# Loads of x and stores of y moved from SyncE's DMA queue to ScalarE's, in an eight-core decoder layer

### Which function is being tuned?

```python
xp = layer_norm(concat([meta, x_prompt]), ln_in_g, ln_in_b)      # 16 + 2048 rows of 1024 per core
xs = layer_norm(x_sample, ln_in_g, ln_in_b)                      # 16 x 8 rows per core
...
proj = x @ w_in + b_in                                           # 1024 -> 5120: u, conv GLU, gate_a, gate_b
y, h_re, h_im = s5_scan(u, ...)                                  # diagonal complex state-space scan
z = gelu(y); pa = (z * sigmoid(z @ w_glu + b_glu)) @ w_a_out
cv = silu(layer_norm(causal_depthwise_conv(glu, conv_w) + conv_b))
pb = cv @ w_b_out + b_b_out
mix = (gate_a * pa + gate_b * pb) @ w_o + b_o
x = layer_norm(ALPHA * x + mix, ln1_g, ln1_b)
x = layer_norm(ALPHA * x + relu(x @ w_ff1 + b_ff1) ** 2 @ w_ff2 + b_ff2, ln2_g, ln2_b)
```

### Which lines change?

The loads of x and the stores of y are issued by ScalarE's instruction stream. The wait for the slot that a load fills, and the wait for the two copies that a store reads, move with them from SyncE to ScalarE; the wait for the copies stands once, ahead of the store, where SyncE waited after each copy.

```diff
     def do_entry_load(T, n):
...
-        SP.wait(xs_free[sl])
+        ACT.wait(xs_free[sl])
         for (src, r0, r1) in st["src"]:
-            ev_ld = xs_sem[sl].add(nc.sync.dma_start(out=XS[r0:r1, sl, :], in_=src))
+            ev_ld = xs_sem[sl].add(nc.scalar.dma_start(out=XS[r0:r1, sl, :], in_=src))
         T.xs_slot[n] = (sl, ev_ld)
...
     def do_out(T, n, half):
...
         BK.release(b, e)
-        SP.wait(e)
+        T.ev[("yh", half)] = e
         if half == 1:
+            ACT.wait(T.ev[("yh", 0)], e)
             for (dst, r0, r1) in st["dst"]:
-                ev_o = ys_sem[sl].add(nc.sync.dma_start(out=dst, in_=YS[r0:r1, sl, 0:D]))
+                ev_o = ys_sem[sl].add(nc.scalar.dma_start(out=dst, in_=YS[r0:r1, sl, 0:D]))
             ys_free[sl] = ev_o
```

### What did one profiled run look like?

The page is one execution under the profiler, slowest core; times in us unless marked ns, Lnnn a source line. Parts: engine busy times, 40 slices in busy tenths (PEclk is TensorE's granted clock), DMA queues, the critical chain, the costliest instruction groups (busy, mean ns, idle before and its releaser), DMA issues.

```text
span 2270.9 us, 45923 instructions; the slowest of 8 cores (2242.2 to 2270.9 us)
## 1 busy us (share of the span) xinstructions
PE 1492.1 (66%) x18122; PEld 860.5 (38%) x18122; DVE 781.1 (34%) x1439; ACT 843.9 (37%) x1290; POOL 457.7 (20%) x1154
## 2 busy tenths in 40 slices
PE   0047344437755666678898669798658798657495
PEld 0025222323532233345554345554334554334153
DVE  4524044524312224434124434223435223223323
ACT  1134247423312136424225634225633223552323
POOL 4300472000017400000471000273000075000000
PEclk9977676658987788779999769999869899778798
DMA  2455854266367774343656343656356476535141
GB/s 57 117 194 179 243 186 151 111 247 214 109 225 258 266 260 135 119 187 130 195 183 191 116 154 128 207 180 189 120 176 189 162 209 174 146 121 193 63 168 50
DMA packets 98303, 380.42 MB, mean 168 GB/s; under 512 B 19487, under 2 KB 51423, under 8 KB 59533
## 3 DMA queue, kind: packets, MB, share of 16 engines
q1 hardware_dynamic: 97949, 376.22, 50.1%
q0 software_dynamic: 144, 1.28, 0.3%
HBM read 314.82 MB, written 65.36 MB: 167 GB/s over the span
## 4 chain that ended last, share of the span: by engine, by line
PE 38%; DMA 19%; DVE 13%; ACT 12%; issue 12%; SPq 3%; POOL 2%; DVEq 0%; ACTq 0%; POOLq 0%
PE PS L934 25%; DMA STG<-wall 11%; PE PS L963 5%; DMA X4B<-gsc 2%; ACT L1266 2%; ACT WSL L483 2%; PE PS L1168 2%; ACT L1251 2%; DMA yp<-STG 2%; DVE LNA L1232 2%; PE PS L1327 1%; PE PS L1320 1%; DVE MX L1395 1%; DVE TMP L1391 1%; DMA WSL<-wsc 1%
## 5 line engine op out<-in xcount | busy, mean ns | idle before, releaser
L934 PE MATMUL PS<-MX,WSL 128*128 128x440 bf16 (+1 forms) x1600 | 333.1, 370 | 79.0 <-ACT G L1460 25.5
L934 PE MATMUL PS<-G,WSL 128*128 128x440 bf16 (+1 forms) x1280 | 246.6, 356 | 26.3 <-ACT G L1460 19.6
L934 PEld LDWEIGHTS PS<-MX,WSL 128*128 128x128 bf16 x1600 | 162.1, 102 | 242.7 <-issue 121.0
L1460 ACT ACTIVATE G<-PS,VECS 128x440 bf16<-128x440 f32 (+1 forms) x160 | 97.5, 624 | 240.3 <-PE PS L934 240.3
L934 PE MATMUL PS<-XB,WSL 128*128 128x440 bf16 (+1 forms) x640 | 153.6, 402 | 46.5 <-ACT G L1266 46.5
L934 PEld LDWEIGHTS PS<-G,WSL 128*128 128x128 bf16 x1280 | 127.0, 100 | 145.3 <-issue 37.9
L963 PE MATMUL PS<-XB,WSL 128*32 128x110 bf16 (+1 forms) x5120 | 136.9, 280 | 48.1 <-issue 42.6
L483 ACT ACTIVATE WSL<-STG 128x2048 bf16<-128x2048 f32 x34 | 64.9, 1909 | 272.3 <-DMA STG<-wall 272.3
L963 PEld LDWEIGHTS PS<-XB,WSL 128*32 128x32 bf16 x5120 | 127.1, 116 | 58.0 <-issue 57.7
L1464 DVE TENSOR_TENSOR G<-G 128x440 bf16<-128x440 bf16 (+1 forms) x160 | 62.1, 388 | 209.3 <-ACT G L1460 206.5
L1168 PE MATMUL PS<-X4B,WSL 128*32 128x440 bf16 (+1 forms) x1280 | 86.7, 416 | 67.9 <-DMA X4B<-gsc 58.3
(11 more groups left out here) (187 smaller groups left out, 2399.1 us busy)
## 6 DMA issues: line engine op xcount, KB each, us to landing
WSL<-wsc SPq DMA_DIRECT2D x136, 1024.0 KB, 5.6
STG<-wall SPq DMA_DIRECT2D x68, 1024.0 KB, 8.9
wsc<-WSL SPq DMA_DIRECT2D x34, 1024.0 KB, 4.8
WSL<-winsc SPq DMA_DIRECT2D x20, 1024.0 KB, 5.6
WSL<-cssc SPq DMA_DIRECT2D x20, 1024.0 KB, 6.6
X4B<-gsc SPq DMA_DIRECT2D x128, 117.0 KB, 8.2
WSL<-cwsc SPq DMA_DIRECT2D x10, 1024.0 KB, 5.7
WSL<-kwsc SPq DMA_DIRECT2D x10, 1024.0 KB, 6.7
```

What stands on the lines that cost most here:

```text
L934: ins = MM(PS[:, b, 0:NT], lhsT=wm[:, kc, o4 * 128:(o4 + 1) * 128], rhs=rhs_fn(kc0 + kc), start=(start0 and kc == 0), stop=(stop_last and ...
L1460: e = ACT.mark(ACT.raw.activation(out=T.HDN[:, ol, :], in_=PS[:, b, 0:NT], func=AF.Relu, bias=V("b_ff1", oc), scale=1.0))
```

### How long did it take before?

| | |
|---|---|
| time, median of 3 | 2267.22 us (2266.86 to 2315.72) |
| time of the profiled execution | 2272.25 us |
| span of its slowest core | 2270.9 us |
| TensorE matmul busy | 1492.1 us (66%) |
| ScalarE busy | 843.9 us (37%) |
| VectorE busy | 781.1 us (34%) |
| SyncE's and the other hardware queues (q1): packet time of 16 engines | 50.1% |
| bytes moved | 380.42 MB, mean 168 GB/s |
| chain that ended last | PE 38%, DMA 19%, DVE 13%, ACT 12%, issue 12% |

### What did the forecast say?

ScalarE was taken to set the pace where the change acts, with store landings on the chain at tile boundaries; 15 us gained less 9 us of issuing and end costs gave about 6 us, hence 2261 us, between 2240 and 2285.

### Faster or slower?

Change in run time: -0.78%.

The change is a gain, a small one. The ratio of the time after to the time before is 0.9922, with a 95% interval of 0.9900 to 0.9945. This ratio, like those of the experiments, leaves out the executions in which one die or both ran at a lower clock (9 of the 20 after), while the medians of all 20, 2268.81 us before and 2266.16 us after, count them. Of the median before, the ratio stands for 17.7 us (0.0078 x 2268.81), between 12.5 and 22.7. The profiled execution took 2248.77 us, its slowest core 2247.4 us. Its granted clocks were 0.837 to 0.848 on the cores, against 0.837 to 0.846 before, with the same mean of 0.843, so the clock does not explain the gain.

What follows compares the result with a forecast made beforehand.

Steps and rivals of the forecast that it cites:

- the mechanism at the boundaries: Tile boundaries: kwsc load, held by SyncE, shares engines with two stores; third output piece awaits first store's landing, 34.6 us in all.
- the size of that gain: Four tile boundaries: a store's landing falls to 4 to 6 us, giving back 3 to 4 us each, 12 to 16 us.
- the cost of issuing on ScalarE: ScalarE issues three stores per boundary, at most 0.73 us each: 8 us in all, plus perhaps 1 us at the end.
- the loads lie where ScalarE is idle: Loads of x, issued by ScalarE: claimed to fall in its idle time; no gain or cost for them in the sum.
- The way to the other side: ScalarE stands at transposes freeing XS, its casts and evacuations late: about 2325 us; chance 0.07 for slower by over 2%.
- The sum: Whole kernel: 15 us from landings less 9 us for issues and the end, about 6 us gained, 2261 us.

### Why was the prediction right in its range, and which terms were off?

**The main cause of the gain.** The change shortens the time by 0.78% (ratio 0.9922, interval 0.9900 to 0.9945, about 17.7 us) because two x loads in the first tile no longer stand behind weight staging in SyncE's order, so that VectorE gets its x rows sooner, and because at each tile boundary the store that holds a staging slot lands sooner, no longer in the company of a 1 MB weight load that SyncE held back. Each half is worth about half: with the loads alone on ScalarE the ratio was 0.9947, with the stores alone 0.9954. No second queue is needed for either. Both are measured on the mean of the cores as stretches from the conv statistics of a tile to its LN1, the first tile's for the loads and the four later ones (the tile boundaries) for the stores. With everything left on SyncE, one wait moved so that the weight load goes out before the stores took the four tile boundaries from 588.4 to 577.9 us (after the change: 579.2) and the ratio to 0.9959. Two x loads issued earlier took the first tile's stretch from 259.1 to 250.8 us (after the change: 250.8); but that edit also moved weight casts in VectorE's order, and its whole time, ratio 0.9982 (0.9957 to 1.0007), shows no gain clear of noise. The two edits were not run together. Nor is the queue without effect: with loads and stores on ScalarE's queue and SyncE waiting as before, so that the weight load still goes out with the stores, the boundaries took 581.2 us. The Trainium skill (DMA: Bandwidth & Descriptors, section "Issuing engines are not separate DMA queues") says that transfers issued from several engines run on the same 16 DMA engines and interleave, so that a second issuing engine saves only issue time. The trace agrees that the engines are shared: a store on its own queue but beside a 1 MB weight load still had a median landing of 6.9 us, against 3.0 us on the shared queue without that company. What was saved here, though, is mostly not issue time (0.35 us a store) but waits ahead of the issue: the first tile's stretch gained 8.3 us by two x loads.

**Right: the mechanism at the boundaries.** The forecast said that a 1 MB weight load was held back by SyncE's wait for ScalarE's copy, went out with the stores, and made them land late, so that the third output piece waited for its staging slot. After the change the load goes out 13 us ahead, the median landing falls from 7.7 to 3.2 us, and the waits for slots from 70.2 to 5.4 us.

**Off: the size of that gain.** The forecast took a landing of 4 to 6 us and turned all that it saved, 3 to 4 us at each boundary, into time. The landing is shorter than that, and ScalarE's last copy of output comes 4.7 us sooner at the first boundary; but VectorE's last copy comes 2.7 us sooner, and VectorE's copy of the scan's states, which follows it and for which TensorE waits, only 2.1 us (2.1, 1.6 and 0 us at the later boundaries). The pieces are called one per matmul group, so beyond that they wait for TensorE. When SyncE was made to keep its old waits, the median landing was 6.9 us and the slot waits were 43.0 us, and the boundaries still took only 581.2 us: most of the last part of the wait is off the path. The four stretches gave 9.2 us in all, where 12 to 16 were forecast before costs.

**Wrong: the cost of issuing on ScalarE.** The forecast subtracted 8 us for the issues at the boundaries (at most 0.73 us each) and 1 us at the end. An issue takes 0.35 us, and most of it lies beside ScalarE's own running activation: one lay at 901.66 us within an activation of 0.63 us begun at 901.42 us. The next activation began at 902.11 us, 0.69 us after that one; two of this kind with no issue between them begin 0.52 us apart in the median, so an issue held ScalarE up by about 0.17 us. With the stores alone moved to ScalarE the boundaries took 579.1 us, against 577.9 us with the stores on SyncE and its wait moved: no cost that can be told from noise. At the end one of ScalarE's copies waits for VectorE's, 1.54 us of idle time where it was 1.11, but the time from the last LN2 to the end is 29.14 us on the mean of the cores before and after.

**Wrong: "the loads lie where ScalarE is idle", with nothing in the sum for them.** This is the step that failed most: it looked at the engine that issues a load, and not at the one that waits for its data. In the first tile's stretch VectorE idled 16.60 us for the third x block, with a weight cast behind it in its own order; the next staging load waited for that cast. After the change that wait is 5.82 us. The stretch gives 8.3 us, nearly half of the gain (with the loads alone moved it gave 9.2 us), and the x loads (8.68 and 10.37 us) stood on the chain of before to be read.

**The way to the other side did not come about.** The forecast priced it at about 2325 us: ScalarE would stand at the transposes that free the x slots, as SyncE did for 94.7 us. ScalarE's waits for transposes ahead of its copies are 38.7 us before and 42.3 us after: since ScalarE's copy of a block's first half waits for nearly the same transposes anyway, the slot's wait adds little.

**The sum.** 15 less 9 gave 6 us gained, where 17.7 were measured: 9.2 at the boundaries for the 15, with no cost of issuing to be seen in it for the 9, and 8.3 that were not counted. The time stayed within the range of 2240 to 2285 us (0.9922 x 2268.81 = 2251.1 us), and within 2%. There is luck in that: at the boundaries a gain put too high and a cost put too high cancelled in part, and the range was wide enough for a gain that was left out. What stays open is small: outside the stretches named, the profiled execution after was 8.8 us shorter than that before, but the two executions profiled differ by 27.7 us on the mean of the cores, where the medians over all executions that the ratio counts differ by 18.4. So most of it lies in which executions were profiled, and the gain of 17.5 us that the stretches show fits the 18.4.

### What carries over to other kernels?

Where one engine issues nearly all DMA in program order, look at what stands ahead of each transfer in that order: a wait for one buffer can hold a large load until it collides with the stores, and a small load can stand behind staging traffic while an engine waits for it with other work behind. Moving one wait gave the stores what a second queue gave them (ratio 0.9959 against 0.9954); issuing two loads one piece earlier shortened their stretch as much, though the whole time (0.9982) did not show it clear of noise. When a transfer is to become faster, follow its data through the engines that wait for it, in their order, up to the one that sets the end: at the first boundary 4.7 us gained at ScalarE's last copy were 2.1 us at the copy for which TensorE waits.

### What was not expected of the hardware?

ScalarE's DMA issues overlapped its running activations, at a small price: two stores issued at 901.66 and 903.36 us (0.35 us each) lay within activations of 0.63 us that began at 901.42 and 903.12 us, and the activations behind them began 0.69 us after these, where 0.52 us is the median without an issue between. And a 0.5 MB store has a median landing of 6.9 us from a queue of its own where 1 MB weight loads go out beside the stores, and of 3.0 us from a shared queue with those loads out of the way.
